# Low planes of a weight fill on GpSimd: one operation of 1024 columns in place of four of 256

### Which function is being tuned?

```python
# layer 1
u = layer_norm(h) * (1 + sc1) + sh1                  # sc, sh, g from cond @ w_ada
z = u @ w_in                                         # 8 blocks of 1024 columns
y_a = hgrn2_mixer(zq, zf, zi, zg) @ w_proj_a         # 8 heads, chunked recurrence
y_b = gmlp_mixer(zu, zv) @ w_proj_b
mix = (gate_a * y_a + gate_b * y_b) @ w_out
ffn = (silu(u2 @ W_a) * (u2 @ W_b)) @ w_ffn_out      # inner width 2816
# layers 2 and 3, the same block twice
proj = rms(x) * norm1 @ w_in                         # attention, RWKV-7, retention, 3 gates
mixed = g0 * (attn @ w_attn_o) + g1 * (rwkv @ w_rwkv_o) + g2 * (ret @ w_ret_o)
x = x + mixed @ w_out
x = x + (silu(h2 @ w_gate) * (h2 @ w_up)) @ w_down
```

### What does the change do?

`lo_part` makes the low plane of a fill with one GpSimd instruction of 1024 columns. It computes the same values into the same places, in the same order of fills, with the same waits and the same semaphore.

```diff
             def lo_part(f, j):
 
                 pool.wait_ge(hi_ready, f + 1)
-                for part in range(4):
-                    to = j * FILL + part * FILL // 4
-                    of = j % 2 * FILL + part * FILL // 4
-                    ins = nc.gpsimd.tensor_tensor(w_lo[:, to:to + FILL // 4], w_raw[:, of:of + FILL // 4],
-                                                  w_hi[:, to:to + FILL // 4].bitcast(F32), ALU.subtract)
+                to, of = j * FILL, j % 2 * FILL
+                ins = nc.gpsimd.tensor_tensor(w_lo[:, to:to + FILL], w_raw[:, of:of + FILL],
+                                              w_hi[:, to:to + FILL].bitcast(F32), ALU.subtract)
                 ins.then_inc(lo_ready, 1)
```

### What did one profiled run look like?

How to read it: one execution, slowest core, us unless ns; L and a number is a source line. 1 busy time by engine, 2 the same in 40 slices (tenths; PEclk the granted TensorE clock), 3 DMA queues, 4 the chain that set the end, 5 groups by cost and what they waited for, 6 DMA issues and landing times.

```text
span 2959.6 us, 52244 instructions
## 1 busy us (share of the span) xinstructions
PE 2920.5 (99%) x20740; PEld 2343.7 (79%) x20740; DVE 1260.5 (43%) x1789; ACT 1095.9 (37%) x1537; POOL 1460.3 (49%) x1824
## 2 busy tenths in 40 slices
PE   8999999999999999999999999999999999999999
PEld 5887778868888777777778888887777777888887
DVE  5827742361110358433757222225844374732210
ACT  4455653342232443224453322224312445432222
POOL 4643355535555356224337555665622433755555
PEclk9999999999999999999999999999999999999999
DMA  6721122213223233225343322333322533332333
GB/s 267 279 95 51 56 94 93 96 47 107 99 93 108 70 121 118 72 80 215 104 149 125 98 94 99 100 106 117 118 71 83 209 111 134 134 100 92 99 101 127
DMA packets 104759, 335.17 MB, mean 113 GB/s; under 512 B 10608, under 2 KB 11024, under 8 KB 103824
## 3 DMA queue, kind: packets, MB, share of 16 engines
q1 hardware_dynamic: 77648, 277.06, 27.9%
q10 hardware_dynamic: 26944, 55.67, 5.1%
HBM read 303.84 MB, written 28.84 MB: 112 GB/s over the span
## 4 chain that ended last, share of the span: by engine, by line
PE 78%; issue 8%; POOL 6%; DVE 4%; ACT 1%; DVEq 1%; DMA 1%; ACTq 0%; POOLq 0%; SPq 0%
PE psum L402 66%; POOL w_lo L373 6%; PE psum L751 5%; DVEq L1661 1%; DMA arena<-scratch 1%; DVE XL L1664 1%; PE psum L497 0%; PE psum L1002 0%; PE psum L982 0%; PE psum L507 0%; DVE arena L1674 0%; PE psum L996 0%; DVE arena L2311 0%; PE psum L1018 0%; PE psum L690 0%
## 5 line engine op out<-in xcount | busy, mean ns | idle before, releaser
L373 POOL TENSOR_TENSOR w_lo<-w_raw,w_hi 128x256 fp32r<-128x256 f32 x1820 | 1460.1, 833 | 1494.3 <-ACT w_hi L1054 1345.8
L402 PE MATMUL psum<-XH,w_hi 128*128 128x512 f32 x2592 | 1046.3, 404 | 11.2 <-DVE arena L1891 3.5
L402 PE MATMUL psum<-XL,w_hi 128*128 128x512 f32 x2592 | 1012.1, 390 | 0.0
L402 PE MATMUL psum<-XH,w_lo 128*128 128x512 f32 x2592 | 1011.9, 390 | 0.0
L1054 ACT ACTIVATE w_hi<-w_raw 128x1024 fp32r<-128x1024 f32 x436 | 460.3, 1056 | 695.4 <-PE psum L402 602.7
L402 PEld LDWEIGHTS psum<-XH,w_hi 128*128 128x128 f32 x2592 | 487.2, 188 | 136.0 <-issue 19.6
L402 PEld LDWEIGHTS psum<-XL,w_hi 128*128 128x128 f32 x2592 | 487.4, 188 | 104.1
L402 PEld LDWEIGHTS psum<-XH,w_lo 128*128 128x128 f32 x2592 | 487.8, 188 | 100.8 <-issue 7.4
L402 PE MATMUL psum<-HH,w_hi 128*128 128x512 f32 x976 | 383.6, 393 | 3.7 <-DVE arena L2241 3.5
L402 PE MATMUL psum<-HL,w_hi 128*128 128x512 f32 x976 | 380.6, 390 | 0.0
L402 PE MATMUL psum<-HH,w_lo 128*128 128x512 f32 x976 | 380.4, 390 | 0.0
(11 more groups left out here) (325 smaller groups left out, 2345.2 us busy)
## 6 DMA issues: line engine op xcount, KB each, us to landing
w_raw<-in_fills SPq DMA_DIRECT2D x456, 512.0 KB, 3.3
scratch<-arena ACTq DMA_DIRECT2D x86, 256.0 KB, 2.0
arena<-in_fills SPq DMA_DIRECT2D x32, 512.0 KB, 4.2
arena<-scratch ACTq DMA_DIRECT2D x10, 1024.0 KB, 7.9
arena<-in_w_ada SPq DMA_DIRECT2D x4, 2048.0 KB, 19.0
H<-scratch ACTq DMA_DIRECT2D x4, 2048.0 KB, 16.2
scratch<-H SPq DMA_DIRECT2D x2, 2048.0 KB, 8.1
arena<-scratch SPq DMA_DIRECT2D x32, 128.0 KB, 3.8
```

The lines of the kernel that those rows point to most:

```text
L373: ins = nc.gpsimd.tensor_tensor(w_lo[:, to:to + FILL // 4], w_raw[:, of:of + FILL // 4], w_hi[:, to:to + FILL // 4].bitcast(F32), ALU.subt ...
L402: ins = mm(out_ap, wt[:, w:w + 128], xt[:, x0:x0 + T], start=first and k == 0 and o == 0, stop=last and k == n - 1 and o == 2)
```

### How long did it take before?

| | |
|---|---|
| median of 3 runs | 2963.99 us (2962.61 to 2969.11) |
| the profiled execution | 2961.37 us, span of its instructions 2959.6 us |
| TensorE busy | 2920.5 us, 99% of the span |
| VectorE, ScalarE busy | 1260.5 and 1095.9 us (43%, 37%) |
| GpSimd busy | 1460.3 us, 49% |
| DMA | 113 GB/s on average |

### What was expected?

TensorE, busy 99% of the span, was taken as the bound. Terms -1.3 + 5.1 + 1.6 + 4 + 4 + 2.4 + 0.4 gave +16 us, 2977.6 us profiled and 2979 us predicted; range 2961 to 2996 us.

### Faster or slower?

The kernel now needs 0.84% more time.

| | before | after |
|---|---|---|
| median of the runs, us | 2963.3 (4 runs, 2959.75 to 2969.11) | 2989.67 (4 runs, 2987.83 to 2991.8) |
| profiled execution, us | 2961.37, span 2959.6 | 2988.04, span 2986.2 |
| mean granted clock of TensorE | 0.998 | 0.994 |

The ratio of after to before is 1.0084, 95% interval 1.0071 to 1.0097: the kernel became 26.4 us slower, where the prediction had +16 us for its likeliest case. Lines behind the change have numbers lower by two in the kernel after: line 373 is 371, 402 is 400, 1664 is 1662, 1872 is 1870, 1891 is 1889, 2243 is 2241. I name lines by their numbers before, unless a row shows the other.

The account below looks back on a forecast made before the run.

Parts of the forecast that it names:

- What one operation costs on GpSimd: Low plane of a fill: 0.57 us of exclusion grows with columns, 0.13 us is fixed, so 2.4 us in place of 2.82.
- the signs: What the profile after would show, among it GpSimd busy 1100 to 1200 us and line 1872 at about 2.8 us.
- The hold: VectorE instructions reading two SBUF operands are shut out once for about 2.25 us, in place of four holds of 0.56 us.
- B: No difference: hold given up between pieces, or TensorE's order of blocks swallows the lateness; 2961 to 2969 us, chance 0.23.
- C: Faster: mostly fixed cost, so the hold is shorter than the 1.65 us a fill costs in dense stretches; near 2953 us, chance 0.05.
- From VectorE's lateness to TensorE's: The step by which VectorE's longer waits reach TensorE; it fails if VectorE waits longer and the time stands still.
- Preparation of RWKV: Two preparations of eight fills where VectorE never rests: waiting goes from 1.65 to 1.9 us a fill, +2 us each, +4 us.
- Gated outputs and attention: Each occurs twice: +4 us for both gated outputs, partly absorbed by idle time; +1.2 us per attention, +2.4 us.
- The gMLP: TensorE's one wait for GpSimd, at 410 us, shortens because one operation replaces four parts taking 4.3 us: -1.3 us.
- The half-clock stretches: One more stretch behind the HGRN's longer waits, 8 matmuls each 0.2 us longer: +1.6 us.
- rival A: The forecast itself: one hold of the whole operation, 2969 to 2990 us, chance 0.57.
- Rival D: Much slower: lateness adds up, more half-clock stretches, or 1024 columns cost over four times 256; 2990 to 3005 us, chance 0.15.

Follow-up runs that it names:

- the four sizes: GpSimd's subtraction in instructions of 128, 256, 512 or 1024 columns; shortest instruction 447, 717, 1259 and 2342 ns, longest VectorE wait 333, 566, 1012 and 2127 ns.
- The kernel with the gated outputs alone: One operation of 1024 columns only for fills 223 to 234 and 371 to 382, four of 256 elsewhere; 2977.59 us, ratio 1.0041 to the kernel before.
- the one with the preparation alone: One operation of 1024 columns only for fills 171 to 182 and 319 to 330, four elsewhere; 2971.98 us against 2964.2 for the kernel before, ratio 1.0029.
- that with eighths: Eight operations of 128 columns for every fill, against the kernel before: 2958.62 us, ratio 0.9991; repeated in another job 2964.26 us, ratio 1.0009.
- the kernel with idle products: Kernel after plus four unread matmuls ahead of TensorE's waits in HGRN heads 3 and 5 and each RWKV preparation; 2983.35 us, ratio 1.0061 to the kernel before.

### Why was the prediction right or wrong?

**What one operation costs on GpSimd: right.** 2.4 us was said; 2.34 us at least and 2.40 in the median were measured. What GpSimd's whole busy time would do was wrong and did not agree with itself: the sum had 190 us less and "a little more", which is 1270 us, the signs had 1100 to 1200 us, and 1117.6 were measured. Of the 343 us, some 220 are one undisturbed instruction against four (2.34 and 2.82 us, 455 times), the others fewer interruptions. It cost the forecast nothing, since GpSimd is not late. The step from the 0.57 us of exclusion to a cost per column (0.56 us for 256 columns; measured 2.11 ns x 256 = 0.54 us) carried it. The estimate of 2.25 us, half of what the Trainium skill, GPSIMD Engine Reference (section 3.1), has for 2048 columns of an addition, is 4% low: by the line through the four sizes 2048 columns would take 4.5 us, in agreement with the 4497 ns given there, but the 0.18 us of fixed cost don't halve.

**The hold: right.** 2.25 us was said, 2.13 us is the most that line 2243 waited. Rivals B and C fall with it: B by the four sizes, C because the hold is above the 1.65 us at which the dense stretches break even.

**From VectorE's lateness to TensorE's: right in most stages.** Line 1872's median at 2.8 us, the wait for line 1891 from 3.5 to 8.0 us, the wait for GpSimd from 3.3 to 1.9, nothing in the FFNs: as said. The wait for line 2094, which was to grow, is not in the view after, and one of 2.5 us for line 2084 (here 2082) is in its place. The forecast's terms for waits (the sum without its half-clock stretch) were +14.6 us. The two views of waits have +16.1 us, but at more half clock; with the clock restored 19 us are left (13 to 23), so these terms were right or somewhat low.

**Preparation of RWKV: under-sized.** The step was "as some instructions in between read PSUM, I take 1.9" us a fill. Here is what happens when two fills come together (VectorE, kernel after):

```profile
1164.68 2.87 DVE L2104 SCALAR_TENSOR_TENSOR arena<-arena 128x512 f32<-128x512 f32 x1
1167.48 2.89 DVE L2105 TENSOR_TENSOR arena<-arena 128x512 f32<-128x512 f32 x1
```

Two holds in a row, each 2.2 us over the unblocked 0.68. In a stretch of eight fills eight VectorE instructions wait, 17.3 us together, 2.16 us a fill against 1.65 before. Eight times 0.5 is 4 us for one preparation, where I had 2, and 4.9 and 5.0 were measured. Since VectorE never rests there, the next instruction with two SBUF operands is at most one short instruction away, and PSUM readers in between save next to nothing.

**Gated outputs and attention: the sum right, the shares not.** +4 us was said for the gated outputs and +5.3 measured in the profiled pair, but as +5.8 and -0.5. The second had a wait of 2.7 us for line 2241 and a half-clock stretch in the kernel before already (the stretch at 2518.2 us); after, that wait is gone, and one of 2.3 us with the stretch at 2581.3 us stands further on. The kernel with the gated outputs alone gave +12 to +13 us over its whole length, and its trace shows only +3.1 us in each gated stage and +3.4 us at the end of the first attention, 9.6 us; another 6.6 us arose ahead of its first changed fill, at a lower clock, and are not explained.

**The gMLP: the wait right, the result not.** The wait for GpSimd fell by 1.4 us as said (-1.3), but a half-clock unit at 420.7 us took it back. Other kernels, of which some have four parts there, show units at 412 to 424 us too (the one with the preparation alone, two; that with eighths, one), so this place is not the change's own.

**The half-clock stretches: the term that was mis-sized.** The forecast counted one more, +1.6 us; there are eight more. They stand for +10.5 us in the account of the pair (growth of the span less that of the waits), or +11.6 us by TensorE's busy time; what came back when seven of them were taken away was 6.3 us in the medians and 3.2 us in the traces. By the measured effect the term was low by some 5 us, and the rest of the miss of 10 us is in the waits. That the time still lies in the range of rival A, by 0.3 us, is owed to the width of that range. I had looked for them in the HGRN alone, where a wait of 1.77 us stood ahead of one. But the same forecast lengthened waits in the preparation and in the gated outputs to over 2 us, and there I added only the wait. Rows after show what was missed (the waits beside the stretches that begin at 1137.5 and 1605.1 us; the second begins within the wait):

```profile
1137.27 0.65 PE L400 MATMUL psum<-XH,w_hi 128*128 128x512 f32 x1 [2.53 <-DVE XL L1662]
...
1606.22 0.80 PE L400 MATMUL psum<-HH,w_hi 128*128 128x512 f32 x1 [3.16 <-DVE HL L1662]
```

Rival D, "more waits bring more stretches at half clock (1.6 us each)", described a mechanism that brought the time to A's upper edge, and it should not have stood apart from A: it was a term, not an alternative. That the clock is a cost of its own, apart from the waits, is shown by the kernel with idle products (VectorE as late, clock full, HGRN 3.9 us shorter); its size over the whole kernel, some 6 us, rests on four runs in each of two jobs.

### What carries over to other kernels?

An engine's busy time is the wrong thing to lower when the engine is not late: 343 us less on GpSimd took 1.4 us off the one wait for it, and the kernel became 26 us slower. Where GpSimd reads SBUF beside a VectorE that reads two SBUF operands, the length of one GpSimd instruction is the longest time that one VectorE instruction stands still. So cut it to the size that the late consumer can bear, let it be long where TensorE has banks of cover, and read the largest duration of VectorE's lines, not the mean. And when a forecast lengthens a wait of TensorE, add the clock behind it where TensorE is the late one: in this kernel waits of 1.8 to 3.4 us were often followed by 3.4 or 6.8 us at half clock (which cost time only where TensorE, and not VectorE, was late behind them), and a few idle matmuls ahead of the two worst were worth 0.15% by themselves.

### What was not expected of the hardware?

- **Two executions of the same code differ in the clock.** Behind the wait of 1.77 us in the head at 285 us there is none in the trace before, and one at 288.3 us in that with whole operations in the FFNs only, where nothing ahead of it differs.
- **A GpSimd write of 0.93 us doesn't touch a TENSOR_TENSOR of two SBUF operands** (691 to 702 ns on three lines of 8, 32 and 44 instructions) **but does hold a TENSOR_SCALAR** (1344 ns in place of 540, 1208 in place of 350, once each), and taking most of the reads away gives 16.8 us, 0.54%. That bounds what making the low planes without reads by GpSimd could bring; it wasn't tried.
- **GpSimd is held in turn at every size**: its longest instruction is 1.8 us over its shortest at 1024 columns (4162 and 2342 ns), 1.8 us at 512 (3052 and 1259 ns), 2.1 us at 128 (2510 and 447 ns). Beside each of them runs one long VectorE instruction that reads a single SBUF operand of 4096 columns and started first (here in the kernel after):

```profile
49.73 2.29 DVE L1810 TENSOR_SCALAR H<-H 128x4096 f32<-128x4096 f32 x1
...
50.12 4.16 POOL L371 TENSOR_TENSOR w_lo<-w_raw,w_hi 128x1024 fp32r<-128x1024 f32 x1 [7.22 <-ACT w_hi L1147]
```

VectorE's ends at 52.02 us, and 2.34 us ahead of GpSimd's end is 51.94 us: GpSimd waits for one whole instruction of VectorE, as VectorE does for one of GpSimd's.
